# The per-token input's gates: summed by token in wide pairs instead of by column

### What does this kernel compute?

```python
gate = jax.nn.sigmoid(rmsnorm_2(h, g_pre_ple) @ w_ple_gate + b_ple_gate)   # 1024 x 1024
e = p @ w_ple_in                                                           # 256 -> 1024
h = h + rmsnorm_2(gate * e, g_post_ple)
```

### Which lines change?

1. **Rows.** Bias and gain must be rows now. In the mixer's gate loop TensorE turns 16 of their columns (4 transposes after each of four panels, into `aux`), and ScalarE copies each four to `ple_rows`.
2. **`w_ple_in`.** The panel's products are by token: 24 matmuls of 512 columns in place of 48 of 256.
3. **Gate panels.** `w_ple_gate` is read as two wide pairs (`wide`): half a pair is 4 blocks of rows by 512 columns. `x` times gain is the stationary operand, the weights move; 48 matmuls of 512 columns for a pair. The first pair runs by `ple_first`. `fill` is gone: both pairs use `op_hi` and `op_lo`, and the norm's factor, now one number per token and so per partition (`rtok`), is multiplied in as the bank is read (`biased`).
4. **Second norm.** Sigmoid, times `ple_et`, squares with a running sum (`accum_out`) on ScalarE; roots of 128 tokens at a time.
5. **End.** TensorE copies `x` into `acc` with the identity (float32), then adds the gated and gained values turned back by a diagonal matrix of roots. ScalarE reads banks 0 and 1 into `x`, VectorE banks 2 and 3.

```diff
@@ second_block
             for i in range(4):
                 e = cp(11776 + i * PC, "A", ("gate_bias", sga[:, 2 * i:2 * i + 2, :], "b_gate_2", KD + 2 * i, None))
+                step("ple_rows", i=i, free=n_act)
+                n_act += 1
                 step("mixed", i=i, evac=e, dil_op=rs_dil)
...
-            f = pre_norm("g_pre_ple_2", 0)
-            for i in range(4):
-                e = panel(kpn(ap["w_ple_gate_2"][0])[:, :, i * PC:(i + 1) * PC], KD, PC, "A", u_op,
-                          [("u_ready", 4 * f)], by="act", ple=i,
-                          evac=("gate_bias", gate_t[:, 2 * i:2 * i + 2, :], "b_ple_gate_2", 2 * i, None))["n"]
-                step("ple", i=i, evac=e, gain="g_post_ple_2")
...
-            n = norm_sum("gated")
-            x_update("post_gated", norm=n, gain="g_post_ple_2")
+            step("gained", gain="g_pre_ple_2", at=0, n=count["fill"] + 1)
+            n = norm_sum("x", "fill", gain="g_pre_ple_2", at=0, root=None, by_token=True)
...
+            for q in range(2):
+                r = wide(kpn(ap["w_ple_gate_2"][0]), 2 * q * PC, [], None, op=g_op(len(ops)), by="dve",
+                         ple=dict(q=q, norm=n, n=count["fill"]))
+                step("ple_gate", q=q, r=r, rows=rows_n, norm=n)
...
@@ TensorE
+                for m in range(NT):
+                    col_bank_free(pe, r0["c"] + m - 3)
+                part(0, 0)
+                part(0, 1)
+                pe.wait_ge(sem("w_lo_ready"), p + 1)
+                part(2, 0)
+                part(2, 1)
+                pe.wait_ge(sem("w_hi_ready"), p + 2)
+                part(0, 2)
+                part(0, 3)
+                parts(dict(p=p, norm=r0["ple"]["norm"]))
...
+                pe.wait_ge(sem("parts_copied"), n)
+                for m in range(NT):
+                    last = mm(aux[:, T + m:T + m + 1], rstd[:, P * m:P * m + P], ones[:, 0:1])
+                last.then_inc(sem("norm_summed"), 1)
...
+            def ple_turn_rows(r):
+
+                i = r["i"]
+                if i:
+                    pe.wait_ge(sem("act_evac"), r["free"])
+                if i == 4:
+                    return
+                for t in range(4):
+                    col = c(("b_ple_gate_2", "g_post_ple_2")[i // 2], 4 * (i % 2) + t)
+                    last = pe.transpose(aux[:, P * t:P * t + P], col.broadcast_to([P, P]), ident)
+                last.then_inc(sem("rows_turned"), 1)
...
+                for b in range(4):
+                    mm(bank[b], ident, x[:, 2 * b:2 * b + 2, :].rearrange("p a t -> p (a t)"), True, False)
+                for m in range(NT):
+                    pe.wait_ge(sem("ple_diag"), m + 1)
+                    for b in (0, 2, 1, 3):
+                        for t in range(2):
+                            f = 2 * b + t
+                            last = mm(bank[b][:, T * t + P * m:T * t + P * m + P], ple_u[:, m, P * f:P * f + P], ple_diag[m],
+                                      False, m == 1)
@@ ScalarE
                     ln_exp_tables()
-                    split_hi_to(r["panel"] + 2)
+                    if not r.get("by_token"):
+                        split_hi_to(r["panel"] + 2)
...
                 act.wait_ge(sem("norm_summed"), r["n"])
+                if r.get("by_token"):
+                    rstd_from(rtok, aux[:, T:T + NT], 1.0 / (32 * D)).then_inc(sem("rstd_ready"), 1)
+                    act.preload_act_table_set("sigmoid_and_others")
+                    return
...
+                    act.activation(ple_rows[:, i, :], aux[:, :], ACT.Copy).then_inc(sem("act_evac"), 1)
...
@@ VectorE
+                def biased(m, s):
+                    stt(gate_t[:, m, q, s], colb[:, (w["c"] + m) % 3, s], rtok[:, m:m + 1], ple_rows[:, q, s],
+                        ALU.mult, ALU.add).then_inc(sem("dve_evac"), 1)
...
+                gated(0, whole, 3)
+                gain(0, 3)
+                dve.wait_ge(sem("panel_used"), w["p"] + 1)
+                biased(1, first)
+                biased(1, second)
+                gated(1, first, 4)
+                gated(1, second, 5)
+                link(gain(1, 5))
```

More of the change, by code:

```diff
@@ L318, in panel, with wide @@
             return r
-        def wide(w, c0, ready, dst, between=None, fn=ACT.Copy):
-            nonlocal n_col, n_act
+        def wide(w, c0, ready, dst, between=None, fn=ACT.Copy, op=None, by="act", ple=None):
+            nonlocal n_col, n_act, n_dve
+            count["wide"] += 1
             for half in range(2):
@@ L705, in second_block @@
                 rs.append(r)
+            rows_n = n_act
             for i in range(4):
+                if i == 1:
+                    step("ple_rows", i=4, free=rows_n)
                 if i == 3:
@@ L777, in build @@
                     last_row["sums"] = r
+            if what == "panel" and r.get("ple") and r["ple"]["q"] + r["half"] == 0:
+                r["first_half"] = last_x["first"]
             if what == "panel" and r["kind"] == "row" and r["last"]:
@@ L1142, in gemm @@
                             pe.wait_ge(sem("rstd_ready"), r["norm"])
[L1143 to L1148, removed]
+                        for kk in range(2):
+                            xh, xl = r["xop"](kk)
+                            for part in range(3):
+                                last = mm(o, (xh, xl, xh)[part][:, P * (i // 2):P * (i // 2) + P],
+                                          (wh, wh, wl)[part][:, kk, 2 * T * (i % 2):2 * T * (i % 2) + 2 * T],
+                                          kk == 0 and part == 0, kk == 1 and part == 2)
                         if i < 3:
                             last.then_inc(sem("p_bank"), 1)
+                elif r["kind"] == "W" and r["ple"] and r["ple"]["q"] == 0:
+                    if r["half"] == 0:
+                        ple_first(r, panels[p + 1])
+                    return
                 elif r["kind"] == "W":
@@ L1820, in norm_sum @@
                 if r["inside"]:
-                    pair = r["src"] != "gated" and panels[r["panel"]].get("pair")
+                    pair = panels[r["panel"]].get("pair") or panels[r["panel"]].get("ple")
                     for b in range(4):
@@ L1887, in fill, with ple_end @@
+            def ple_end(r):
+                for b in (0, 1):
+                    act.wait_ge(sem("ple_bank"), 2 * b + 1)
+                    act.activation(x[:, 2 * b:2 * b + 2, :].rearrange("p a t -> p (a t)"), bank[b], ACT.Copy).then_inc(sem("act_evac"), 1)
             def fill(r):
@@ L2345, in x_update @@
                     split_lo_to(r["panel"], True)
-                if r["kind"] == "post_gated":
-                    strips_copied(sums[0])
-                    for i in (6, 7):
-                        ins = ts(u32[:, i, :], gate_t[:, i, :], c(r["gain"], i), None, ALU.mult)
-                    link(ins)
                 if r["kind"] not in ("half", "whole"):
@@ L2758, in _, with ple_end @@
+            def ple_end(r):
+                for m in range(NT):
+                    dve.wait_ge(sem("rstd_ready"), r["norm"] + m + 1)
+                    ts(ple_diag[m], ident, ple_root[:, m:m + 1], None, ALU.mult).then_inc(sem("ple_diag"), 1)
+                for b in (2, 3):
+                    dve.wait_ge(sem("ple_bank"), 2 * b - 2)
+                    dve.tensor_copy(x[:, 2 * b:2 * b + 2, :].rearrange("p a t -> p (a t)"), bank[b]).then_inc(sem("x_updated"), 1)
             run = {"panel": panel, "norm_sum": norm_sum, "final_strips": final_strips, "final_x": final_x, "acc_out": acc_out_, "op_lo": op_lo_, "gained": gained, "x_update": x_update, "gate_rows": gate_rows,
```

183 lines of the change are left out of this document (127 added, 56 removed).

### What did one profiled run look like?

The page is one execution under the profiler, slowest core; times in us unless marked ns, Lnnn a source line. Parts: engine busy times, 40 slices in busy tenths (PEclk is TensorE's granted clock), DMA queues, the critical chain, the costliest instruction groups (busy, mean ns, idle before and its releaser), DMA issues.

```text
span 1751.5 us, 29790 instructions
## 1 busy us (share of the span) xinstructions
PE 1717.1 (98%) x12774; PEld 1549.5 (88%) x12774; DVE 1120.2 (64%) x1303; ACT 962.4 (55%) x1123; POOL 139.2 (8%) x124
## 2 busy tenths in 40 slices
PE   9999999999999999999999999999999999999996
PEld 8878999898889888999898889987988789999996
DVE  6665789575567555689665556664455556765557
ACT  5544697564446444687564446644444564644445
POOL 1000005000000000004000000792000000000000
PEclk9999999999999999999999999999999999999998
DMA  8555553255655555554146566464455425555550
GB/s 282 170 190 177 174 169 98 75 178 183 195 190 168 193 192 192 157 173 141 57 148 199 178 204 199 155 202 168 145 192 170 154 79 167 169 178 192 183 179 25
DMA packets 202899, 290.78 MB, mean 166 GB/s; under 512 B 4656, under 2 KB 162480, under 8 KB 202640
## 3 DMA queue, kind: packets, MB, share of 16 engines
q1 hardware_dynamic: 202320, 287.11, 50.4%
q0 software_dynamic: 448, 1.77, 0.3%
HBM read 287.81 MB, written 1.05 MB: 165 GB/s over the span
## 4 chain that ended last, share of the span: by engine, by line
PE 84%; ACT 7%; DVE 6%; issue 2%; DMA 1%; SPq 0%; DVEq 0%; ACTq 0%
PE colb L1006 54%; PE acc L1006 29%; ACT w_hi L1643 2%; DVE u L2276 1%; DVE w_lo L2178 1%; DMA raw<-ffn_up 1%; PE acc L1206 0%; DVE x L2314 0%; DVE u L2313 0%; PE colb L1572 0%; ACT arena L2127 0%; DMA x<-x_t 0%; DVE arena L2447 0%; ACT op_hi L1795 0%; ACT arena L2112 0%
## 5 line engine op out<-in xcount | busy, mean ns | idle before, releaser
L2178 DVE TENSOR_TENSOR w_lo<-raw,w_hi 128x2048 fp32r<-128x2048 f32 x269 | 625.9, 2327 | 371.5 <-ACT w_hi L1643 370.7
L1643 ACT ACTIVATE w_hi<-raw 128x2048 fp32r<-128x2048 f32 x269 | 512.0, 1903 | 241.6 <-PE acc L1006 183.6
L1006 PE MATMUL colb<-u_both,w_hi 128*128 128x256 f32 (+1 forms) x3072 | 519.4, 324 | 1.4 <-ACT act_t L1742 0.8
L1006 PEld LDWEIGHTS colb<-u_both,w_hi 128*128 128x128 f32 x3072 | 450.4, 190 | 50.3 <-ACT u_both L1890 2.8
L1006 PE MATMUL colb<-u_both,w_lo 128*128 128x256 f32 x2112 | 274.8, 283 | 0.7 <-DVE w_lo L2178 0.7
L1006 PEld LDWEIGHTS colb<-u_both,w_lo 128*128 128x128 f32 x2112 | 267.2, 191 | 7.0 <-DVE w_lo L2178 1.4
L1006 PE MATMUL colb<-w_hi,u_both 128*128 128x512 f32 (+1 forms) x608 | 141.3, 381 | 0.0
L1006 PEld LDWEIGHTS colb<-w_hi,u_both 128*128 128x128 f32 x608 | 108.9, 188 | 21.1 <-issue 0.3
L1006 PE MATMUL acc<-op_hi,w_hi 128*128 128x256 f32 x544 | 98.5, 290 | 0.9 <-ACT arena L2040 0.9
L1006 PE MATMUL acc<-w_lo,op_hi 128*128 128x512 f32 x384 | 95.2, 390 | 3.3 <-DVE w_lo L2178 3.3
L1006 PE MATMUL acc<-w_hi,op_hi 128*128 128x512 f32 x384 | 96.3, 392 | 0.4 <-ACT w_hi L1643 0.4
(11 more groups left out here) (348 smaller groups left out, 1840.1 us busy)
## 6 DMA issues: line engine op xcount, KB each, us to landing
raw<-w_in SPq DMA_DIRECT2D x78, 1024.0 KB, 5.1
raw<-ffn_up SPq DMA_DIRECT2D x44, 1024.0 KB, 5.3
raw<-ffn_down SPq DMA_DIRECT2D x44, 1024.0 KB, 4.9
raw<-ffn_gate SPq DMA_DIRECT2D x43, 1024.0 KB, 5.3
raw<-w_up SPq DMA_DIRECT2D x16, 1024.0 KB, 5.4
raw<-w_down SPq DMA_DIRECT2D x16, 1024.0 KB, 4.9
raw<-w_out SPq DMA_DIRECT2D x8, 1024.0 KB, 4.9
raw<-w_ret_out SPq DMA_DIRECT2D x8, 1024.0 KB, 4.9
```

The source lines that it names most:

```text
L1006: return pe.matmul(o, a, b, start=start, stop=stop, skip_group_check=True)
L1643: act.activation(split_view(w_hi, r), raw[:, p % RAW_SLOTS, 0:r["kt"] * r["nc"]], ACT.Copy)\
L2178: tt(split_view(w_lo, r), raw[:, p % RAW_SLOTS, 0:r["kt"] * r["nc"]], split_view(w_hi, r).bitcast(F32), ALU.subtract).then_inc(sem("w_lo_r ...
```

### What were the times without the change?

| | us |
|---|---|
| median of 3 runs | 1755.0 (1754.13 to 1756.03) |
| the profiled execution | 1753.33 |
| its span, first to last instruction | 1751.5 |
| TensorE busy in it | 1717.1 (98%), granted clock 0.996 on average |
| VectorE, ScalarE, GpSimd busy | 1120.2, 962.4, 139.2 |

### What did the forecast say?

TensorE, holding 84% of the chain that ended last, was taken as the bound. +4.6 − 3.2 + 1.3 = +2.7 us on the profiled 1753.3 gave 1756.0; with 1.7 for the three runs' median, 1757.7 us, range 1753.3 to 1760.9.

### What happened to the run time?

Change in run time: +0.33%.

The changed kernel takes **1759.34 us** (median of 20 runs, 1756.57 to 1762.92), the kernel before beside it 1754.07 (20 runs). The ratio is **1.0033, 95% interval 1.0026 to 1.0040**: 5.3 us between the medians, 5.8 by the ratio. The forecast was 1757.7, +2.7 on the profiled execution of before. The profiled execution took 1757.18 (span 1755.4), 3.85 us more than the profiled one of before.

The account below looks back on a forecast made before the run.

Parts of the forecast that it names:

- Gate loop: Mixer's gate loop: sixteen added transposes (1.8 us) and three TensorE waits for ScalarE (3.5 us), net +4.6 us.
- what came back: Gate loop: longer TensorE rounds make the 0.34 and 0.31 us waits for splits at `w_o` vanish.
- Rival 4: Gate loop absorbs its waits and transposes under the splits, leaving the tail's gain alone: 1751.8 us; chance 0.11.
- `w_ple_in`: This panel's products get 0.3 us shorter, but TensorE waits for the next chunk behind it: 0 taken.
- Two waits: PLE's products: TensorE waits 2.1 us for the third panel's rounding, then 2.2 us for a bank VectorE frees.
- Tail: PLE's end: the last bank is read at 1745.7 instead of 1748.75, −3.05, with 0.2 more −3.2 us.
- an earlier first `w_lo`: MLP norm: VectorE makes the first panel's `w_lo` a little earlier than before, worth some 0.2 us.
- The stores: Behind the last update of `x`: the last store starts then, before and after, so no change was forecast.
- The clock: PLE: two close idle stretches bring one fall of TensorE's clock, +1.3 us; two chances in three for at least one.
- third rival: PLE: both waits cost clock, 3.4 us lost instead of 1.3, 1759.8 us; decides from 2.1 us lost; chance 0.20.

Follow-up runs that it names:

- experiment 1: Changed kernel, with each group of transposes waiting only for ScalarE's copy of the rows before it, not the panel's read-out: 1.0021 of the kernel before.
- experiment 3: Kernel before, plus only the gate loop's sixteen transposes, ScalarE's copies and their waits, nothing reading the rows: 1.0020 of the kernel before.
- experiment 8: Changed kernel, with the rows transposed behind the MLP norm's total in place of warming records and copied by VectorE: 1.0012 of the kernel before.
- experiment 9: Changed kernel, with rows transposed behind the MLP norm's total and the third `w_hi` rounded before the norm's root: 1748.20 us, 0.9975 of the kernel before.
- experiment 2: Changed kernel, with ScalarE's rounding of the third gate panel (`w_hi`) moved ahead of the norm's root: 1.0001 of the kernel before.
- experiment 4: Changed kernel, with eight products of ones filling each of TensorE's two waits in the gated-input stage: 1.0022 of the kernel before.
- experiment 6: Changed kernel, with transposes waiting only for the previous rows' copy and the third `w_hi` rounded before the norm's root: 1749.19 us, 0.9978 of the kernel before.
- experiment 7: Changed kernel without the products of `x` with the identity at the end, so the output lacks the residual: 1.0060 of the kernel before.
- experiment 5: The changed kernel itself, unedited, timed again beside the variants: 1758.12 us, 1.0033 of the kernel before.
- experiment 11: Kernel before, with eight products of ones filling TensorE's wait ahead of the last norm's strips: 1.0001 of the kernel before.

### Why the prediction came out as it did

The range and its mechanisms held; the size was half of what was measured, 2.7 against 5.3 to 5.8 us. That 1757.7 is only 1.6 off the measured median is partly luck: the forecast started from 1755.0, the median of three runs, which 20 runs put at 1754.07. And that the first profile shows the one short fall of the forecast is luck too, since four other profiles show the long one. Step by step:

- **Gate loop, forecast +4.6: measured +4.30.** Waits 3.46 (forecast 3.5), transposes less what came back 0.84 (forecast 1.15, since four of them lengthen a round by 0.42 and not 0.45, and slightly more came back). Experiments 1, 3, 8 and 9 show both parts. Rival 4, absorption, is refuted.
- **`w_ple_in`, forecast 0: measured +0.03** (211.07 against 211.04 us from the third `w_o` panel to the MLP norm's root). The shift at the norm is 1710.85 − 1706.60 = 4.25: the loop's 4.30, these 0.03, and 0.08 by which the loop began earlier.
- **Two waits, forecast 2.1 and 2.2: measured 1.89 and 1.78**, by the mechanism named; experiment 2 removes both with one moved instruction. They are shorter than forecast because TensorE came to them later: counted from the MLP norm's root it finished the first pair 0.6 us later than I had it, and the third `w_hi` and the free bank came 0.3 to 0.4 later.
- **Tail, forecast −3.2 against before's 42.15, or 38.95 us for the stage without a fall: measured 39.61** (experiment 4). Mis-sized by 0.66: the 0.2 that was subtracted for an earlier first `w_lo` does not show, and of the other 0.5 us 0.3 stood already where the copy of `x` begins, 0.2 came behind it.
- **The stores, forecast nothing: measured +0.8.** The step that failed is "The stores follow; their last one starts then, before and after". It does start then, but within 1.5 us of the three others. Each profile of the whole changed end has 3.5 us or more behind the last result (experiment 6: 1741.33 to 1744.9), experiment 7 with its wider spaced stores 3.2, and the old end 2.8 (experiment 3: 1751.59 to 1754.4).
- **The clock, forecast one fall at +1.3: the first profile shows one, at +1.4; the usual is the long stretch, at +2.3 (in experiment 8 +2.6).** I had given this 0.20 as the third rival, which begins at 2.1 us lost. The step that failed is "I take one fall at +1.3": the profiles of experiments 1, 5, 7 and 8 show one stretch twice as long. The timed runs agree: the mean clock is 0.0020 lower than with both waits filled, and 0.0020 × 1755 / 0.5 is 7 us at half speed, about the length of the stretch of experiment 5 (with neither wait, in experiment 2, it is 0.9985, nearly that of filled waits). This comparison holds between kernels with the same end only, since the mean also counts the time in which TensorE has nothing left to do. Its price is less than the third rival's 3.4, because part of the stretch falls on the second wait.

The sum for the profiled pair: 4.25 − (42.15 − 39.61) + 1.4 + 0.8 = 3.9, and 3.9 was measured between the spans (both profiles have one distant fall, at 851, and no other). With the long stretch it is 4.8. The medians and ratios say 5.3 to 5.8, and the first ratio's interval 4.6 to 7.0. So what is left, 0.5 to 1.0, may be nothing; before's own fall, which stands in the sum at 1.65, could be missing in some of its runs, but the mean clocks of experiments 3 and 11 speak for its being in most of them.

The Trainium skill's "TensorE: Matmul & The Clock Gate", section on oscillation, has short work between waits throttle the engine again at every wait, in a kernel whose waits are longer than the ones here. Here all five profiles with the two waits agree in that the clock falls there. But it falls once: one stretch at 0.50 (3.3 us long in one, 6.4 us or more in the others) that begins 0.9 to 2.5 us behind the end of the first wait and lasts beyond the second. Experiment 3 stands against "every" as well: 1.90 us of idle with the clock at 1.00 behind it.

So the change is a good one in a bad place: with its rows and one rounding moved it is 0.25% faster than the kernel before, as it stands 0.33% slower.

### What carries over to other kernels?

Read what number a wait really waits for: a count taken one step too late cost more here (3.5 us) than the sixteen transposes that were added (0.8). Where an instruction is moved behind a norm's root, look who stands behind the table load; one rounding of 1.9 us held up TensorE twice and its clock besides. When a tail is made shorter, look at its stores as well: here they came closer together, and 0.8 us of the gain went behind the last result.

### What the chip showed that I had not expected

- Less work made the kernel slower: without 3.6 us of products TensorE was idle for 3.87 us, and the next 32 records took 6.57 us in place of 3.84 (experiment 7; that is 2.7 of its 5.0 us). The products of `x` are hidden work, and with them the clock stayed up there.
- The same wait does and doesn't lower the clock: 1.92 us idle in the earlier trace rows with a fall to 0.50, 1.90 us in the same code in experiment 3 with 1.00. The mean clock listed with a run counts such stretches when no profile was taken, but also those behind TensorE's last product, which cost nothing: in the profile of before it is 0.50 from 1745.4 to the end, in that of the changed kernel 1.00.
- Four stores issued within 1.5 us land up to 3.1 us behind their issue, with 1.5 us between issues all within 2.4.
